# A transformer step on eight cores: the down product by halves of its output columns, the last stage begun with the first features

## The edit

A down unit becomes two row tiles by 1024 of the output columns (one half), so its DMA reads two runs of 4 KB for each partition instead of one of 8 KB; all first halves come first, then all second halves. The first half's two banks are copied out, turned, added and split while the second half is multiplied. The last stage starts with step 0 on the first 8 feature tiles of pair 0, then the first half of pair 1, then the second halves of pairs 0 and 1; after that the order is as before. The second half of down is turned after step 0, and the sums of squares come after step 3 (job 6), not after step 1 (job 2). ScalarE and VectorE split three jobs ahead of the last stage instead of one; the table load moves behind the last `g_hi`.

```diff
-PLE_AHEAD = 1
+PLE_AHEAD = 3
 PLE_ROOT = 8
...
 GROUPS = KT // 4
+DOWN_PAIRS = FT // 2
...
         return LATE_SPLIT[(job - JOBS) // 2], (job - JOBS) % 2
-    pair, n = divmod(job - PLE_FIRST, 4)
-    return ("ple", ple_pair(pair)[n % 2]), n // 2
+    pair, half = ple_step((job - PLE_FIRST) // 2)
+    return ("ple", ple_pair(pair)[(job - PLE_FIRST) % 2]), half
...
 
     if kind == "ple":
-        return "job_used", PLE_FIRST + 4 * (i // 2) + 4
+        return "job_used", PLE_FIRST + (6 if i < 2 else 4 * (i // 2) + 4)
...
+
+
+def ple_step(n):
+
+    if n < 4:
+        return n % 2, n // 2
+    return divmod(n, 2)
...
-        down = at("down", F_AT, [P, D_MODEL])
+        down = at("down", F_AT, [P, D_MODEL // 2])
...
-        g_hi = at("g_hi", HIDDEN_AT + 11456, [P, KT, MINE], F32R)
-        g_lo = at("g_lo", HIDDEN_AT + 11456 + 4160, [P, KT, MINE], F32R)
+        g_at = (F_AT + 4160, HIDDEN_AT + 11456)
+        g_his = [at(f"g_hi{n}", g_at[n], [P, KT // 2, MINE], F32R) for n in range(2)]
+        g_los = [at(f"g_lo{n}", g_at[n] + 2080, [P, KT // 2, MINE], F32R) for n in range(2)]
...
+        def down_ps(a):
+            return banks[0:MINE, (a + 2) % 4, :]
+
         def gate_ps(n):
-            return banks[0:MINE, n, :]
+            return banks[0:MINE, (n + 2) % 4, :]
+
+        def four_of(g, a):
+            return g[a // 2][:, a % 2 * 4:a % 2 * 4 + 4, :]
...
-                sp.dma_start(unit_slot(i), w_units[i]).then_inc(w_in[LOADS[i].slot], 16)
+                kind, n = UNITS[i]
+                dst, src = unit_slot(i), w_units[i]
+                if kind == "down":
+                    half, pair = divmod(n, DOWN_PAIRS)
+                    first = AT["down", 2 * pair]
+                    dst = dst.rearrange("p (a n) -> p a n", a=2)
+                    src = w_units[first:first + 2, :, half * JOB:(half + 1) * JOB].rearrange("a p n -> p a n")
+                sp.dma_start(dst, src).then_inc(w_in[LOADS[i].slot], 16)
...
+            def take_down(a):
+                act.wait_ge(job_used, JOBS + UP_JOBS + (a // 2 + 1) * FT)
+                if a >= 2:
+                    act.wait_ge(down_turned, 2)
+                act.activation(down[0:MINE, a % 2 * 512:(a % 2 + 1) * 512], down_ps(a), ACT.Copy).then_inc(down_done, 1)
+
+            def high_g(a):
+                act.wait_ge(hg_done, KT + a + 1)
+                act.activation(four_of(g_his, a), hg[:, 4 * a:4 * a + 4, :], ACT.Copy).then_inc(g_hi_done, 1)
+
             for job in range(FFN_BEFORE, FFN_JOBS + PLE_AHEAD):
                 split_high(JOBS + job)
                 n, at = divmod(job, CHUNK_JOBS)
@@ -935,10 +967,14 @@
                         gate(n)
                     if 1 <= n <= FFN_CHUNKS:
                         high_hidden(n - 1)
-            for a in range(3):
-                act.wait_ge(job_used, JOBS + FFN_JOBS - 1 + a // 2)
-                act.activation(down[0:MINE, a * 512:(a + 1) * 512], banks[0:MINE, a, :], ACT.Copy).then_inc(down_done, 1)
-            act.preload_act_table_set("natural_log_exp_and_others")
+                if job == UP_JOBS + FT + 4:
+                    take_down(0)
+                    take_down(1)
+                if job == UP_JOBS + FT + 15:
+                    high_g(0)
+                    high_g(1)
+            take_down(2)
+            take_down(3)
 
...
-            for a in range(GROUPS):
-                act.wait_ge(hg_done, KT + a + 1)
-                part = slice(4 * a, 4 * a + 4)
-                act.activation(g_hi[:, part, :], hg[:, part, :], ACT.Copy).then_inc(g_hi_done, 1)
-                if a < GROUPS - 1:
-                    split_high(PLE_FIRST + PLE_AHEAD + a)
-
+            for job in range(PLE_AHEAD, 6):
+                split_high(PLE_FIRST + job)
+            high_g(2)
+            high_g(3)
+            act.preload_act_table_set("natural_log_exp_and_others")
             for a in range(GROUPS):
                 part = slice(4 * a, 4 * a + 4)
                 act.activation(f[:, part, :], h[:, part, :], ACT.Square).then_inc(last_sq_done, 1)
-            for job in range(PLE_AHEAD + GROUPS - 1, PLE_JOBS):
+            for job in range(6, PLE_JOBS):
                 split_high(PLE_FIRST + job)
                 if job == PLE_ROOT:
                     act.wait_ge(last_sum_ready, 1)
@@ -1308,6 +1342,18 @@
...
+            def update_h(a):
+                part = slice(4 * a, 4 * a + 4)
+                dve.wait_ge(down_turned, a + 1)
+                chained(dve.tensor_tensor(h[:, part, :], h[:, part, :], down_turned_ps(a), ALU.add), final_done)
+                dve.tensor_tensor(hg[:, part, :], h[:, part, :],
+                                  gain_ple[:, part].unsqueeze(2).to_broadcast([P, 4, MINE]), ALU.mult).then_inc(hg_done, 1)
+
+            def low_g(a):
+                dve.wait_ge(g_hi_done, a + 1)
+                dve.tensor_tensor(four_of(g_los, a), hg[:, 4 * a:4 * a + 4, :], four_of(g_his, a), ALU.subtract)\
+                    .then_inc(g_lo_done, 1)
...
                 split_low(JOBS + job)
@@ -1316,32 +1362,26 @@
                     multiply(n - 1)
                 if at == GATE_JOBS + 5 and 1 <= n <= FFN_CHUNKS:
                     low_hidden(n - 1)
-            dve.wait_ge(job_used, JOBS + FFN_JOBS)
-            dve.tensor_copy(down[0:MINE, 3 * 512:], banks[0:MINE, 3, :]).then_inc(down_last, 1)
-
-            def low_g(a):
-                part = slice(4 * a, 4 * a + 4)
-                dve.wait_ge(g_hi_done, a + 1)
-                dve.tensor_tensor(g_lo[:, part, :], hg[:, part, :], g_hi[:, part, :], ALU.subtract)\
-                    .then_inc(g_lo_done, 1)
-
-            for a in range(GROUPS):
-                part = slice(4 * a, 4 * a + 4)
-                dve.wait_ge(down_turned, a + 1)
-                chained(dve.tensor_tensor(h[:, part, :], h[:, part, :], down_turned_ps(a), ALU.add), final_done)
-                dve.tensor_tensor(hg[:, part, :], h[:, part, :],
-                                  gain_ple[:, part].unsqueeze(2).to_broadcast([P, 4, MINE]), ALU.mult).then_inc(hg_done, 1)
-                if a:
-                    low_g(a - 1)
-                    split_low(PLE_FIRST + PLE_AHEAD + a - 1)
-            low_g(GROUPS - 1)
+                if job == UP_JOBS + FT + 12:
+                    update_h(0)
+                    update_h(1)
+                if job == UP_JOBS + FT + 18:
+                    low_g(0)
+                    low_g(1)
+            for job in range(PLE_AHEAD, 5):
+                split_low(PLE_FIRST + job)
+            update_h(2)
+            update_h(3)
+            low_g(2)
+            low_g(3)
+
...
-            for job in range(PLE_AHEAD + GROUPS - 1, PLE_JOBS):
+            for job in range(5, PLE_JOBS):
                 split_low(PLE_FIRST + job)
                 if job >= 14 and job % 8 == 6:
                     finish(job // 8 - 1)
...
+            def turn_down(a):
+
+                pe.wait_ge(down_done, a + 1)
+                if a == 0:
+                    pe.wait_ge(hidden_lo_done, FFN_CHUNKS)
+                for m in range(4):
+                    start = (a % 2 * 4 + m) * P
+                    mm = pe.transpose(down_turned_ps(a)[:, m, :], down[0:MINE, start:start + P], ident[0:MINE, 0:MINE])
+                mm.then_inc(down_turned, 1)
+
             for job in range(UP_JOBS, FFN_JOBS):
                 pe.wait_ge(w_lo_done, JOBS + job + 1)
-                k, part = divmod(job - UP_JOBS, 2)
-                if k % 4 == 0 and part == 0:
+                half, k = divmod(job - UP_JOBS, FT)
+                if k % 4 == 0 and half == 0:
                     pe.wait_ge(hidden_lo_done, k // 4 + 1)
+                if k == 0:
+                    pe.wait_ge(silu_done, FFN_CHUNKS - 1 + half)
+                    pe.wait_ge(hidden_done, FFN_CHUNKS - 1 + half)
                 for a in range(2):
-                    if k == 0 and a == 0:
-
-                        pe.wait_ge(silu_done, FFN_CHUNKS)
-                        pe.wait_ge(hidden_done, FFN_CHUNKS)
                     w_h, w_l = (w[:, a * 512:(a + 1) * 512] for w in (w_high(JOBS + job), w_low(JOBS + job)))
-                    mm = three(banks[0:MINE, 2 * part + a, :], (hidden_hi[:, k, :], hidden_lo[:, k, :], w_h, w_l),
+                    mm = three(down_ps(2 * half + a), (hidden_hi[:, k, :], hidden_lo[:, k, :], w_h, w_l),
                                k == 0, k == FT - 1)
                 mm.then_inc(job_used, 1)
                 if job == UP_JOBS + GATE_JOBS - 1:
                     turn_hidden(FFN_CHUNKS - 1)
-            for a in range(GROUPS):
-                pe.wait_ge(*((down_done, a + 1) if a < 3 else (down_last, 1)))
-                if a == 0:
-                    pe.wait_ge(hidden_lo_done, FFN_CHUNKS)
-                for m in range(4 * a, 4 * a + 4):
-                    mm = pe.transpose(down_turned_ps(a)[:, m % 4, :], down[0:MINE, m * P:(m + 1) * P], ident[0:MINE, 0:MINE])
-                mm.then_inc(down_turned, 1)
```

(26 more changed lines are left out.)

## The program it belongs to

```python
def layer_out(h, o_sb, o_cm, p, ...):
    ...
    f = rmsnorm(h, g_ffn)
    h = h + (jax.nn.silu(f @ w_gate) * (f @ w_up)) @ w_down          # w_down 5632 x 2048
    h = h + jax.nn.sigmoid(rmsnorm(h, g_ple) @ w_ple_gate) * (p @ w_ple_proj)   # w_ple_gate 2048 x 2048
    return h
```

## Where the time went without the edit

| | us |
|---|---|
| median of 3 runs (lowest, highest) | 847.49 (846.82, 848.23) |
| the profiled execution's own time | 847.2 |
| its span, slowest core (all cores 839.5 to 845.5) | 845.5 |
| TensorE busy in the span | 803.9 (95%) |
| VectorE, ScalarE busy | 515.1 (61%), 436.4 (52%) |
| DMA share and rate, 700 to 745 us | 0.99, 339 GB/s |
| DMA share and rate, 820 to 830 us | 0.31, 122 GB/s |
| granted TensorE clock, 790 to 800 us | 0.79 (1.00 from 800 to 838) |
| step 0 of the last stage starts on TensorE | 791.45 |
| one piece added to `h` (L1331), times the gain (L1332), low part (L1325) | 0.41, 0.43, 0.42 |
| ScalarE squares four pieces (L958) | 1.33 |
| chain of waits, share of the span: TensorE, DMA | 65%, 30% |

### Its profile

How to read it: one execution, slowest core, us unless ns; L and a number is a source line. 1 busy time by engine, 2 the same in 40 slices (tenths; PEclk the granted TensorE clock), 3 DMA queues, 4 the chain that set the end, 5 groups by cost and what they waited for, 6 DMA issues and landing times.

```text
span 845.5 us, 12078 instructions; the slowest of 8 cores (839.5 to 845.5 us)
## 1 busy us (share of the span) xinstructions
PE 803.9 (95%) x5000; PEld 621.6 (74%) x5000; DVE 515.1 (61%) x616; ACT 436.4 (52%) x523; POOL 42.7 (5%) x66
## 2 busy tenths in 40 slices
PE   5979999999899999999999999999998999998798
PEld 5979999999878989997555555554454555554697
DVE  5522122223468353137899988877787877777785
ACT  5641212311654110126877777766665766666783
POOL 3300000000222120000000000000000000000000
PEclk9998999999999999999999999999999999999899
DMA  9844555443883559999999999999999999999990
GB/s 246 265 137 143 200 201 201 158 173 124 263 291 138 187 196 327 332 335 326 332 342 333 340 332 340 336 333 337 329 340 341 322 340 337 341 326 337 338 327 24
DMA packets 36791, 231.82 MB, mean 274 GB/s; under 512 B 5824, under 2 KB 6592, under 8 KB 10496
## 3 DMA queue, kind: packets, MB, share of 16 engines
q1 hardware_dynamic: 33696, 221.58, 78.0%
q0 software_dynamic: 2896, 9.46, 3.6%
q10 hardware_dynamic: 144, 0.01, 0.0%
HBM read 229.97 MB, written 1.07 MB: 273 GB/s over the span
## 4 chain that ended last, share of the span: by engine, by line
PE 65%; DMA 30%; DVE 2%; ACT 2%; issue 1%; SPq 0%; ACTq 0%
DMA ring<-w_units 29%; PE banks L1365 28%; PE banks L1410 11%; PE banks L1418 10%; PE banks L1540 7%; PE banks L1596 3%; PE banks L1359 1%; PE banks L1477 1%; PE banks L1582 1%; DVE splits L986 1%; PE banks L1458 1%; PE banks L1379 1%; ACT splits L690 1%; DMA gain_mix<-g_mix 1%; PE banks L1447 0%
## 5 line engine op out<-in xcount | busy, mean ns | idle before, releaser
L690 ACT ACTIVATE splits<-ring 128x1024 fp32r<-128x1024 f32 x312 | 320.6, 1055 | 126.1 <-DMA ring<-w_units 85.2
L986 DVE TENSOR_TENSOR splits<-ring,splits 128x1024 fp32r<-128x1024 f32 x280 | 335.1, 1222 | 80.1 <-ACT splits L690 76.4
L1365 PE MATMUL banks<-splits,f_hi 128*65 128x512 f32 x704 | 221.3, 395 | 5.6 <-DVE splits L986 5.3
L1365 PEld LDWEIGHTS banks<-splits,f_hi 128*65 128x65 f32 x704 | 92.1, 135 | 78.9 <-DVE splits L986 19.5
L1365 PE MATMUL banks<-splits,f_lo 128*65 128x512 f32 x352 | 138.4, 393 | 0.0
L1365 PE MATMUL banks<-splits,hidden_hi 128*65 128x512 f32 x352 | 112.1, 400 | 9.6 <-DVE splits L986 5.4
L1418 PE MATMUL banks<-x_all,ring 128*128 128x112 f32 (+1 forms) x768 | 91.7, 280 | 5.3 <-DMA ring<-w_units 5.2
L1418 PEld LDWEIGHTS banks<-x_all,ring 128*128 128x128 f32 x768 | 90.0, 197 | 5.7 <-DMA ring<-w_units 5.4
L1410 PE MATMUL banks<-x_hi,splits 128*128 128x258 f32 x512 | 89.1, 289 | 1.7 <-DVE splits L986 1.7
L1365 PEld LDWEIGHTS banks<-splits,hidden_hi 128*65 128x65 f32 x352 | 46.1, 137 | 49.6 <-DVE splits L986 20.5
L1410 PEld LDWEIGHTS banks<-x_hi,splits 128*128 128x128 f32 x512 | 73.2, 193 | 2.1 <-DVE splits L986 2.1
(11 more groups left out here) (202 smaller groups left out, 759.7 us busy)
## 6 DMA issues: line engine op xcount, KB each, us to landing
ring<-w_units SPq DMA_DIRECT2D x205, 1024.0 KB, 31.7
x_all<-x_t SPq DMA_DIRECT2D x8, 516.0 KB, 11.8
ring<-w_units SPq DMA_DIRECT2D x2, 512.0 KB, 9.5
h<-x_own POOLq DMA_DIRECT2D x1, 520.0 KB, 8.5
y_t<-y SPq DMA_DIRECT2D x4, 130.0 KB, 2.3
k_t<-k_ring POOLq DMA_DIRECT2D x8, 32.5 KB, 2.0
w_mix<-w_s_t SPq DMA_DIRECT2D x1, 256.0 KB, 6.0
b_mix<-b_s SPq DMA_DIRECT2D x1, 256.0 KB, 5.1
```

The lines of the kernel that those rows point to most:

```text
L690: act.activation(w_high(job), src, ACT.Copy).then_inc(w_hi_done, 1)
L986: dve.tensor_tensor(w_low(job), src, w_high(job), ALU.subtract).then_inc(w_lo_done, 1)
L1365: mm = pe.matmul(acc, s, m, start=first and n == 0, stop=last and n == 2, **kw)
```

## A guess before measuring

Bound by the weight stream until 784.9 us and TensorE after 800.85; in the hand-over between, a 0.8 us gain against losses of 1.5 and 2.8 makes 3.5, with 0.3 later 3.8 us: 851.0 us, range 846.0 to 854.5.

## Measured

The edit cost 1.5% of the run time.

| | before | after |
|---|---|---|
| median, us (runs of the comparison) | 847.86 | 860.43 |
| ratio, 95% interval | | 1.0147 (1.0122 to 1.0172) |
| profiled execution's own time, us | 847.2 | 858.85 |
| its span, slowest core, us | 845.5 | 857.1 |
| DMA rate from 640 to 780 us, mean of the cores | 336.0 GB/s | 329.5 GB/s |

The kernel became slower by 12.6 us. A and B cut each core's execution in two: what comes before A is the weight stream, what comes after it is the hand-over and TensorE's last stage. Of the mean core's loss of 9.9 us, 4.4 lie before A and 5.5 behind it (50.78 to 56.24 us). On the slowest core the two profiled executions differ by 11.6 us; the last 1.0 us of the 12.6 is the distance of these two executions from their medians.

What follows compares the result with a forecast made beforehand.

Steps and rivals of the forecast that it cites:

- the order of the hand-over: Between stream and last stage: step 0 early, step 2 after a wait, step 3, the sums, then step 4 near 810.0 us.
- moves the same bytes: Weight stream until 784.9 us: bytes unchanged, so the second of the first two units still lands at 784.95 us.
- a rival without a price: Second rival for slower: down units' halved rows (4 KB, not 8) slow the stream, "some us more"; no chance of its own.
- The gap before step 4: Last stage: step 4 starts near 810.0 us, 2.8 us after the sums, which end near 807.2; before, it started at 806.5.
- 3.5 us up to step 4: Hand-over: sum of the loss up to step 4 near 810.0 us, where before it started at 806.5.
- 0.3 us for all that follows: Last stage after step 4: 12 steps remain either way, with 0.3 us lost to a later gap.
- Step 0 was to start 3.5 us after the split: Last stage's start: step 0 near 788.5 us instead of 791.45, after the second unit lands at 784.95.
- Step 2 was to come 13.2 us after it: Last stage: step 2 near 798.2 us, behind unit 3's landing near 791.2 and queued splits, updates and features; a 0.8 us gain.
- step 3 was to come after 17.5 us: Last stage: step 3 near 802.5 us, not 801.0, behind ScalarE's table load, squares and splits; a 1.5 us loss.
- its 3.8 us on 847.5: Whole kernel: predicted total loss, 3.5 us up to step 4 plus 0.3 us for a later gap.
- the early step 0 turns into a wait: Hand-over: step 0's earlier start (788.5, not 791.45 us) gains only a wait, since the next steps hang on VectorE.
- The strongest way to the other side: Hand-over: ScalarE and VectorE run further ahead, covering the root's wait; ends near 844 us; faster overall given 0.15.

## Looking back

### Why the prediction was wrong

The prediction said 851.0 us (846.0 to 854.5), slower; measured were 860.43 us against 847.86, a ratio of 1.0147. The direction and the order of the hand-over came as argued; the time did not, because one term was left at zero and another was too small.

The main cause of the slowdown is two costs, of about equal weight as far as their intervals tell. One is the load of the halved down units: each picks every other 4 KB out of two units. With only these units laid out so that a load reads its 1 MB whole, the changed kernel took 5.4 us less (2.6 to 8.2; its excess over the kernel before fell from 1.47% to 0.83%), and put alone into the kernel before, such loads made it 1.32% slower (1.0098 to 1.0166). The other is that ScalarE waits for the sums of squares behind the split of job 8 of the last stage (a job is half a unit). With that wait moved behind job 11, and nothing else, the changed kernel took 6.2 us less (2.7 to 9.7; from 1.47% to 0.74%), of which 4.1 us were gained between the first split of the last stage and its last two steps, where this wait acts. With both, 0.32% (0.04% to 0.59%) was left.

**Step that failed: the stream.** The prediction held that the change "moves the same bytes", so that the first two units of the last stage would "still" be there at 784.95 us, and it kept the halved runs as a rival without a price. The bytes are the same, but they came later: the first waiting split of the last stage stood at 786.38 us on the mean core, against 781.97 before. The term of 0 us was one of 5.4 by the experiment that took it away. The rival named the right loads and only half of the reason. In the kernel before, halving the runs inside a unit that is read whole cost only 0.21% (0.06% to 0.36%); it is the skipping that costs there. In the changed kernel the halves and the skipping were taken away together, so their shares are not known for it.

**A second share that was too small: behind the wait for the sums.** The last stage's 16 steps are counted from 0. The gap before step 4 was forecast as 2.8 us and measured as 2.93, on every core. Step 4 was to start 810.0 - 784.95 = 25.05 us after the split that waits for the stream, and on the mean core it did so after 25.4 us (26.2 on the slowest one). What was missing is what an idle TensorE does next: it ran at 0.54 and 0.61 of the clock from 816 to 820 us, and steps 4 and 5 took 7.21 us instead of 5.67. The prediction put 3.5 us up to step 4 and 0.3 us for all that follows; on the mean core it was 3.7 and 1.7 us. So the hand-over cost 5.5 us and not 3.8. With the stream's 5.4 that makes 10.9 of the 12.6 us; the rest is not assigned and lies within the intervals. The kernel before had the same low level in its own hand-over, with a granted clock of 0.79 from 790 to 800 us, in the table ahead of the prediction; it was not carried over to the new gap. The Trainium skill (TensorE: Matmul & The Clock Gate, "What's actually happening") names two levels, 1.2 GHz after idling and 2.4 GHz after sustained work, and the trace agrees: matmuls of this shape start 0.21 us apart up to 819.4 us and 0.12 us apart after it.

**What held.** Step 0 was to start 3.5 us after the split; it did so 793.84 - 790.33 = 3.51 us after it. Step 2 was to come 13.2 us after it, and came after 13.2 us on the mean core (14.0 on the slowest one); step 3 was to come after 17.5 us and came after 17.6. Part of this is luck: the pieces that the prediction names for step 2 add up to 797.1 and not to 798.2, one split of about 1.1 us short, and its 3.8 us on 847.5 make 851.3 and not 851.0. That the early step 0 turns into a wait held too: with both costs taken away the way from that split to the last two steps is 52.4 us, against 50.8 before, so the new order of the steps gains nothing and loses 1.6 us. The strongest way to the other side, that ScalarE and VectorE run far enough ahead to cover the root's wait, did not occur: ScalarE stood idle for 5.47 us in front of the root.

**What stays open.** How the skipped 4 KB make whole units late is shown in part. With and without the skipping, in runs of 4 KB in the kernel before, the rate from 640 to 780 us was the same (333.6 and 333.8 GB/s, means of the cores), but the down product took 142.9 us with it and 134.7 without: the bytes came as fast, and whole units were complete later. The Trainium skill (DMA: Bandwidth & Descriptors, "Why a DMA increments its semaphore by 16 and not by 1") says that the up to 16 engines of a DMA finish independently and that the semaphore counts them. The traces agree: from the first to the last of the 16 increments of a load it was 12.7 us with the skipping and 3.8 without, on one chip (medians over the down loads of all cores), 8.9 us more, beside 8.2 us in the down product. Why the engines drift apart when every other 4 KB is skipped is not shown. Nor do the sizes add up exactly: the same kind of load costs 11 us in the kernel before and 5.4 us in the changed one. The spread goes the same way: against units read whole in runs of 8 KB, and across chips, it was 12.7 instead of 6.8 us in the kernel before, and only 9.1 instead of 6.0 us in the changed one, where the rate fell too (338.0 GB/s with whole units, 329.5 with halves). In the changed kernel the two loads that share a pair of units are half a stage apart; that this is the reason was not tried.

### What to carry to other kernels

Where a stream of weights sets the pace, a new order of use is also a new order in memory: lay the data out as they will be read, and price a load by when whole units arrive, not by its bytes or its GB/s. When work that another engine waits for is moved back (here the sums), move the wait back too: every split queued behind it stands still, and TensorE pays the gap (2.93 us here) and then a stretch at its lower clock (1.5 us more on the slowest core). An early start is worth only what the next step's inputs allow; if they come from the same queues as before, it becomes a wait.

### What the runs showed of the hardware that was not expected

- At the same DMA rate and a DMA share of 1.00, units read by picking every other 4 KB out of 2 MB were complete later than units read as two full blocks of 512 KB: 8.2 us over the 44 units of the down stage (142.9 against 134.7 us), 9 us in the time of the kernel. The 16 increments of one load's semaphore were spread over 12.7 us instead of 3.8 (medians).
- With 256 pieces a unit, the median time from issue to landing is 23 to 24.5 us, with or without the skipping, and with 128 pieces 34 us. At one unit in about 3.1 us that is some 8 units under way instead of 11. That alone cost at most 0.36%. What sets the number was not tried.
- 2.93 us of idle time (behind 2.0 us of one-column matmuls) was followed by about 3 us at TensorE's lower level; where the gap was taken away the clock stayed at 1.00.
- One chip granted 0.82 to 0.83 of the clock on all cores in the down stage. There TensorE took 3.15 us a unit and hid the stream, the kernel before took 875.95 us, and a change of the loads was invisible (1.0003). A change of the stream has to be judged at full clock.
